# Token numbers to slots by a product in four column groups, and a one-column sigmoid ahead of the router's

### Which function is being tuned?

```python
s = jax.nn.sigmoid((x @ w_router).astype(F32))
sb = s + router_bias.astype(F32)
sbg = sb.reshape(-1, N_GROUPS, EXPERTS_PER_GROUP)
gscore = jnp.sum(lax.top_k(sbg, GROUP_SCORE_K)[0], axis=-1)
g = jnp.argmax(gscore, axis=-1)
gmask = jnp.arange(N_GROUPS)[None, :] == g[:, None]
masked = jnp.where(gmask[:, :, None], sbg, -jnp.inf).reshape(-1, N_EXPERTS)
_, eid = lax.top_k(masked, TOP_K)
w = jnp.take_along_axis(s, eid, axis=1)
w = w / jnp.sum(w, axis=-1, keepdims=True)
gate = jnp.sum(jax.nn.one_hot(eid, N_EXPERTS, dtype=F32) * w[..., None], axis=1)
a = jnp.einsum('nd,edf->nef', x, w_gate)
u = jnp.einsum('nd,edf->nef', x, w_up)
act = jax.nn.silu(a) * u * gate[..., None].astype(x.dtype)
return jnp.einsum('nef,efd->nd', act, w_down).reshape(B, T, D)
```

### What was edited?

The ten products are made with the 128 x 32 matrix of numbers and weights as the stationary operand, each in one of four groups of 32 columns, so that the result has the 4 x 32 partial rows on partitions and the slots on 128 columns. ScalarE copies this to SBUF, and one more product with a 0/1 matrix of 128 x 32 adds the four groups and turns the result to slots on partitions. A sigmoid of one column into an unused tile is put ahead of the evacuation of the last tile.

```diff
-        pick16 = sb("pick16", [P, NE])
-        pick2 = pick16[:, 0:2]
+        pick32 = sb("pick32", [P, 2 * NE])
+        pick16, pick2 = pick32[:, 0:NE], pick32[:, 0:2]
+        spare = sb("spare", [P, 1])
...
+        sums_T = M["xgT"][:, 10 * P:11 * P]
...
                 for q in range(2 * NT):
-                    mm = mmul(bank[6][:, 0:32], onehot[:, q, :], sent[:, q].rearrange("p o e -> p (o e)"),
-                              start=(q == 0), stop=(q == 2 * NT - 1))
-                mm.then_inc(S("ids_mm"), 1)
+                    g = q % 4
+                    mm = mmul(bank[6][32 * g:32 * g + 32, P:2 * P], sent[:, q].rearrange("p o e -> p (o e)"), onehot[:, q, :],
+                              start=(q < 4), stop=(q + 4 >= 2 * NT), tile_position=(0, 32 * g))
+                mm.then_inc(S("rt_sum"), 1)
+                pe.wait_ge(S("rt_copied"), (l + 1) * (NT + 1))
+                mmul(bank[6][:, 0:32], sums_T, pick32[:], start=True, stop=True).then_inc(S("ids_mm"), 1)
...
                 router_copy(l, NT - 2)
+                A_(spare[:], half[:], ACT.Sigmoid)
                 h2_evac(l, NT - 1)
                 router_copy(l, NT - 1)
-                act.wait_ge(S("rt_sum"), l * NT + NT)
+                act.wait_ge(S("rt_sum"), l * (NT + 1) + NT)
                 A_(rt[0].rearrange("p t e -> p (t e)"), bank[R_BANK[l]][:, 0:NT * NE], ACT.Sigmoid).then_inc(S("sig_s"), 1)
+                act.wait_ge(S("rt_sum"), (l + 1) * (NT + 1))
+                A_(sums_T, bank[6][:, P:2 * P], ACT.Copy).then_inc(S("rt_copied"), 1)
...
-            v.tensor_reduce(pick16[:], ident[:].rearrange("p (g c) -> p c g", g=4)[:, 0:NE, :], AX.X, ALU.add)\
+            v.tensor_reduce(pick32[:], ident[:].rearrange("p (g c) -> p c g", g=4), AX.X, ALU.add)\
                 .then_inc(S("pick2_set"), 1)
```

More of the change, by code:

```diff
@@ L948, in router_sum @@
             def router_sum(l, t):
-                pe.wait_ge(S("rt_copied"), l * NT + t + 1)
-                mmul(bank[R_BANK[l]][:, t * NE:(t + 1) * NE], s_T[:, tile_cols(t)], pick16[:], start=True, stop=True)\
+                pe.wait_ge(S("rt_copied"), l * (NT + 1) + t + 1)
+                mmul(bank[R_BANK[l]][:, t * NE:(t + 1) * NE], s_T[:, tile_cols(t)], pick16, start=True, stop=True)\
                     .then_inc(S("rt_sum"), 1)
```

### What does the profiler show before the change?

One profiled execution on the slowest core, in us unless ns is written; L12 is line 12 of the kernel. 1 busy time (PEld: TensorE's weight loads), 2 busy tenths in 40 slices (PEclk: granted clock), 3 DMA queues, 4 the chain that ended last, 5 costly groups with the idle time before them and its releaser, 6 DMA issues.

```text
span 1859.6 us, 16869 instructions
## 1 busy us (share of the span) xinstructions
PE 1713.9 (92%) x6202; PEld 952.8 (51%) x6202; DVE 643.1 (35%) x1111; ACT 251.3 (14%) x538; POOL 180.8 (10%) x274
## 2 busy tenths in 40 slices
PE   4999999999999999999968999898999999689995
PEld 2864374644765456644444444354666664444442
DVE  2333323433233433333462332322333324423334
ACT  5000000000000000000121110321223221111111
POOL 1000000000001100010001222110000000012221
PEclk8999999999999999999987999999999999789998
DMA  9423452123412251112483999830000023749994
GB/s 339 160 91 136 147 212 90 46 91 136 147 45 90 74 183 70 67 68 90 148 293 125 342 341 349 251 119 0 23 22 5 7 81 124 238 128 342 345 344 139
DMA packets 159358, 281.21 MB, mean 151 GB/s; under 512 B 11428, under 2 KB 106424, under 8 KB 154184
## 3 DMA queue, kind: packets, MB, share of 16 engines
q1 hardware_dynamic: 144616, 236.39, 36.3%
q0 software_dynamic: 9248, 33.61, 6.9%
q10 hardware_dynamic: 5440, 10.49, 1.5%
HBM read 247.09 MB, written 33.37 MB: 151 GB/s over the span
## 4 chain that ended last, share of the span: by engine, by line
PE 78%; SPq 7%; DMA 7%; DVE 4%; issue 2%; ACT 1%; ACTq 0%; POOL 0%; DVEq 0%; POOLq 0%
PE banks L1127 15%; PE banks L1017 10%; PE banks L992 8%; PE banks L1189 7%; PE banks L1309 4%; PE banks L1408 4%; SPq L601 3%; PE banks L1206 3%; PE banks L1111 3%; PE banks L1119 3%; SPq L602 3%; PE banks L1102 2%; PE banks L891 2%; DMA wr<-in_moe_w_down 2%; PE banks L1341 2%
## 5 line engine op out<-in xcount | busy, mean ns | idle before, releaser
L1127 PE MATMUL banks<-wr 128*128 128x512 f32 x640 | 281.2, 592 | 0.0
L1189 PE MATMUL banks<-wr,arena 128*128 128x512 f32 x512 | 232.0, 607 | 9.8 <-DMA wr<-in_moe_w_down 6.5
L1127 PEld LDWEIGHTS banks<-wr 128*128 128x128 f32 x640 | 119.4, 190 | 139.7 <-issue 139.7
L1017 PE MATMUL banks<-wr 128*128 128x256 f32 x768 | 173.3, 385 | 4.1 <-ACT arena L1520 2.4
L1017 PEld LDWEIGHTS banks<-wr 128*128 128x128 f32 x768 | 147.8, 193 | 29.2 <-issue 4.5
L1189 PEld LDWEIGHTS banks<-wr,arena 128*128 128x128 f32 x512 | 96.9, 194 | 124.3 <-issue 123.5
L992 PE MATMUL banks<-wr,arena 128*128 128x512 f32 x320 | 142.9, 602 | 3.1 <-ACT arena L1514 3.1
L1206 PE MATMUL banks<-wr,arena 128*128 128x512 f32 x256 | 115.4, 593 | 0.9 <-ACT arena L1608 0.9
L992 PEld LDWEIGHTS banks<-wr,arena 128*128 128x128 f32 x320 | 60.4, 193 | 74.0 <-issue 72.0
L1554 ACT ACTIVATE arena<-banks 128x512 f32<-128x512 f32 x40 | 23.9, 597 | 520.4 <-PE banks L1127 520.4
L816 POOL DMA_INDIRECT acc_dram<-arena,put_ids x30 | 60.5, 2015 | 264.4 <-DVE arena L2065 264.4
(11 more groups left out here) (269 smaller groups left out, 1968.1 us busy)
## 6 DMA issues: line engine op xcount, KB each, us to landing
wr<-in_w_ada SPq DMA_DIRECT2D x24, 2048.0 KB, 7.5
wr<-in_moe_w_gate SPq DMA_DIRECT2D x32, 1024.0 KB, 13.5
wr<-in_moe_w_up SPq DMA_DIRECT2D x32, 1024.0 KB, 16.2
wr<-in_moe_w_down SPq DMA_DIRECT2D x32, 1024.0 KB, 16.5
wr<-in_ret_w_in SPq DMA_DIRECT2D x12, 2048.0 KB, 10.7
wr<-in_ret_w_in SPq DMA_DIRECT2D x8, 1024.0 KB, 8.6
wr<-in_ret_w_out SPq DMA_DIRECT2D x4, 2048.0 KB, 7.6
arena<-mod_rows_dram SPq DMA_DIRECT2D x14, 512.0 KB, 6.8
```

Of the source, the lines that this page charges most:

```text
L1017: mm = mmul(dst[:, r * 256:r * 256 + 256], lhs, rhs, start=(start and r == 0 and k == 0), stop=(k == 3), skip_group_check=True)
L1127: mm = mmul(bank[i % 3][:], hT[:, k, tile_cols(t)], ring8(2 + r)[:, k, :], start=(k == 0), stop=(k == KT - 1))
L1189: mm = mmul(bank[2][:], xgT[:, e.par, k, :], expert_w(e.buf)[0][:, k].rearrange("p g f -> p (g f)"), start=(k == 0), stop=(k == KT - 1))
```

### What were the times without the change?

| | |
|---|---|
| median of 3 runs | 1860.96 us (1854.48 to 1863.13) |
| the profiled execution, its own time | 1861.93 us |
| its span | 1859.6 us |
| TensorE busy | 1713.9 us, 92% of the span |
| VectorE busy | 643.1 us, 35% |
| ScalarE busy | 251.3 us, 14% |
| ended last, TensorE's share of the chain | 78% |

### Faster or slower?

Run time stayed within half a per cent, down by 0.28%.

The changed kernel takes 1856.1 us (median of its runs); the kernel before took 1861.57 us in the same comparison. The ratio is 0.9972 with a 95% interval of 0.9963 to 0.9981, so 3.5 to 6.9 us less; two of its 20 executions, at 2632 and 3680 us, were in a slower state and are left out of the ratio. The profiled execution took 1856.0 us, its span 1854.2 us.

The account below looks back on a forecast made before the run. The routing chain, handed between engines one at a time with nothing overlapping the token-number product, was taken to bound the gain. Terms -4.2 - 1.2 + 0.4 = -5.0 us gave 1856 us, range 1850.5 to 1860.5 us.

Parts of the forecast that it names:

- a change of under half a per cent: Whole kernel: time within 0.5% of before, chance 0.84; faster by over 0.5% had 0.12, slower 0.04.
- The product: Token-number product in each layer's routing: 4.47 us becomes a 2.35 us chain in four groups, saving 2.1 us a layer.
- The price taken from the router's products: Token-number product: 16 router instructions took 1.08 us at the slow clock, so 20 should take about 1.35 us.
- The table load: Ahead of the router's sigmoid: loading early saves only 0.6 us of 1.28 us a layer, 1.2 us in all.
- The first gather: Behind the routing: gather starts 2.7 us earlier, nearer the first weight loads' end; 0.2 us a layer taken off.
- What is saved there moves all later work: Routing chain, token-number product: nothing overlaps it, so its saving, 4.2 us over two layers, moves all later work.
- The 5.0 us forecast: Whole kernel: product -4.2 us, table load -1.2 us, gather +0.4 us, together -5.0 us.
- The way to a slower kernel: Token-number product: groups do not overlap, 20 products of about 0.27 us, 1.9 us a layer more, about 1864 us; slower: 0.04.

### Why the prediction came true, and which of its steps did not

The forecast was 1856 us (1850.5 to 1860.5), with a change of under half a per cent as the likeliest; 1856.1 us was measured, ratio 0.9972 (0.9963 to 0.9981). The main cause of the gain is that the chain from the router to the token numbers, which nothing overlaps, became 5.1 us shorter over both layers: 24.90 and 25.28 us before, 22.36 and 22.71 us after.

- The product was to go from 4.47 us to 1.35 us, with copy and adding product 2.35 us in all. It measured 1.50 us, in all 2.54 us where 4.51 us stood, so 1.97 us a layer against 2.1 forecast. The price taken from the router's products, which have the same form, was 0.15 us too low. That four groups at once are the reason is shown: with all ten products in one group the 20 instructions took 4.26 us and the kernel 1861 us, as before.
- The table load was to give 0.6 us a layer, as it outlasts the last adding product by that much. The traces come near it: with the one-column sigmoid alone the routing was 0.42 and 0.60 us shorter. By "ScalarE: Activation LUTs" of the Trainium skill, section "What ACT_TABLE_LOAD costs", a load takes about 1283 ns and 1380 ns of drain come with it; the rows agree on the 1283 ns and show nothing of the drain, as the next sigmoid started 0.01 us behind a load's end (965.33 against 964.04 + 1.28), so the measurement decides.
- The first gather was to lose 0.2 us a layer by starting nearer to the end of the weight loads. It did not: from the numbers to VectorE's first copy of gathered rows it took 0.13 us longer in layer 0 and 0.39 us less in layer 1. This term of the sum, 0.4 us, was wrong in sign, by 0.7 us in all.
- "What is saved there moves all later work", one for one, is the step that failed. With the one-column sigmoid alone, which saves 1.0 us in the routing, the kernel took 1857.02 and 1855.24 us, ratios 0.9973 (0.9958 to 0.9989) and 0.9965 (0.9953 to 0.9977), so four times and more what was saved. With 0.55 us a layer given back by two further additions on VectorE the ratio was 0.9995 (0.9983 to 1.0007). And both traces of the whole change take 5.7 and 5.6 us less than the kernel before behind the first routing, in stretches whose work is unchanged. The rows put this surplus down to TensorE's clock. The granted clock is 0.50 through most of the routing, where TensorE is busy 12 of 25 us. The first 16 gate and up products behind it took 10.01 and 9.90 us in the two layers before and 9.48 and 9.11 us after, where later ones take 7.03 us. And at the layers' ends it can drop again: eight instructions there took 6.33 us before, at a granted clock of 0.58, and 3.70 us after, at 1.00, behind the same idle time of 3.57 us. That a shorter routing spares this drop is shown less well: with a one-column copy in place of the sigmoid, which saves nothing, those eight took 3.70 us too, and 16 products soon behind them lost 1.70 us instead (8.73 us, not 7.03).
- That the number came out close is in part luck. The 5.0 us forecast were the direct part, measured at 5.1 us in the routing, and the surplus was left out. In the profiled execution of the first comparison something else took as much back: it reached the first routing 5.4 us later than that of the kernel before (961.84 against 956.44 us), in a part where the change widens one reduction and nothing else. A start that was 2.2 us later, a longer wait for a transfer at 260 us and the lower clock of the products behind it (5.41 us where 3.72 us stood) make up most of it. Whether the other executions lost it too isn't known. Timed again, the change reached that point at 957.20 us and took 1852.74 us, ratio 0.9953 (0.9937 to 0.9969), so 5.8 to 11.7 us less. Nine of ten traces of all kernels reach it between 956.4 and 959.3 us. The two comparisons, 3.5 to 6.9 and 5.8 to 11.7 us, are compatible between 5.8 and 6.9 us.
- The way to a slower kernel, four groups that don't overlap, did not occur: the PE row of 1.50 us for 20 instructions rules it out. It was also priced too high, at 0.27 us for each of 20 instructions, where all ten products in one group took 4.26 us, 0.21 us each.

What stays open: what decides at which step the clock falls or comes back, and why the first execution profiled lost time at its start and at 260 us. The traces hold only a part of the surplus: the two profiled executions of the sigmoid alone took 1859.82 and 1861.50 us, near the slow end of their kernel. The times of all executions point the same way. Of 66 executions of the kernel before, the 20 with a mean granted clock of 0.966 or more took 1857.7 us in the median and the other 46 took 1863.0 us; of the sigmoid alone, timed again, 9 of 12 had such a clock, where 3 of 23 of the kernel before had it beside them. In its first timing it was 5 of 10 beside 11 of 24, so there the shares don't explain the gain. The product alone was worth as much as the whole change within the intervals (ratio 0.9967, 0.9952 to 0.9981), so the timings don't show that the surplus of the two parts adds up.

### What carries over to other kernels?

A product with few moving columns and a chain behind it gained here by a swap of the operands and four column groups, even with a copy and an adding product behind (4.51 us became 2.54 us); price it by a row of the same form in the same stretch, at the same clock. In the chain itself a table load was worth only the time by which it outlasted what its function waits for, 0.4 to 0.6 us of its 1.28 us, and it cost nothing in ScalarE's idle time. Where a stretch leaves TensorE idle and its clock falls, half a microsecond of that stretch can be worth several at the end, as it was here: time such a change twice, and test a surplus by giving the saving back.

### What was not expected of the hardware?

A one-column sigmoid, 0.20 us of work and one table load moved by some 6 us, took 4.3 and 7.6 us off the median of an 1861 us kernel in two timings, while a one-column copy in its place took off nothing (ratio 1.0001). Eight instructions of 512 columns behind 3.0 to 3.6 us of idle time took 3.70, 5.11 or 6.33 us: the low clock fell on none, some or most of them (granted clock 1.00 over the 3.70 us, 0.58 over the 6.33 us). With all ten products in one group, in 4.26 us, the clock rose to full in the middle of the routing (1.00 in the adding product); it did not in the kernel before, in 4.47 us, nor with four groups, in 1.50 us.
